# The last scatter of a routed MoE layer: residual added by TensorE in PSUM in place of VectorE in SBUF

### What is the reference?

```python
def expert_choice_moe(h, w_router, w_gate, w_up, w_down):
    ...
    y = jnp.einsum('becf,efd->becd', a, w_down) * gates[..., None].astype(h.dtype)
    return jax.vmap(lambda ib, yb: jnp.zeros((L, D), yb.dtype).at[ib.reshape(-1)].add(yb.reshape(-1, D)))(idx, y)
...
    moe = expert_choice_moe(h, w_router[l], w_gate[l], w_up[l], w_down[l])
    h = layer_norm(DEEPNORM_ALPHA * h + moe, ln3_g[l], ln3_b[l])
```

### What was edited?

A plain fp32 product of the identity with `acc` opens each PSUM bank, and the two fp32r products of the scatter accumulate on it. The adds on VectorE are gone. Statistics and normalization read the two banks. TensorE may overwrite a pair of banks when the normalization that reads it is done. The pairs are banks 6-7, 4-5 and 0-1 in place of 6-7, 0-1 and 2-3.

```diff
-        BANKS3 = (6, 0, 2)
+        BANKS3 = (6, 4, 0)
...
             for tc in range(16):
                 if tc >= 3:
-                    pe.wait_ge(s_scv, 480 + 2 * (tc - 2))
+                    pe.wait_ge(s_lnx, 48 + tc - 2)
                 for db in range(2):
+                    pe.matmul(ps[BANKS3[tc % 3] + db], ident, acc[:, tc, db * 512:(db + 1) * 512], start=True, stop=False)
                     for cc in range(2):
-                        ins = pe.matmul(ps[BANKS3[tc % 3] + db], sel15[tc][:, cc, :], cd3[:, cc, db * 512:(db + 1) * 512], start=cc == 0, stop=cc == 1)
+                        ins = pe.matmul(ps[BANKS3[tc % 3] + db], sel15[tc][:, cc, :], cd3[:, cc, db * 512:(db + 1) * 512], start=False, stop=cc == 1)
                     ins.then_inc(s_scp, 1)
...
                 if t < 16:
-                    for db in range(2):
-                        dve.wait_ge(s_scp, 480 + 2 * t + db + 1)
-                        a = acc[:, t, db * 512:(db + 1) * 512]
-                        dve.tensor_tensor(a, a, ps[BANKS3[t % 3] + db], ALU.add).then_inc(s_scv, 1)
-                    dve.wait_ge(s_scv, 480 + 2 * t + 2)
+                    dve.wait_ge(s_scp, 480 + 2 * t + 2)
                     if t >= 2:
                         dve.wait_ge(s_lnx, 48 + t - 1)
-                    stats_dve(dve, 48 + t, acc[:, t, 0:512], acc[:, t, 512:1024], s_lnv)
+                    stats_dve(dve, 48 + t, ps[BANKS3[t % 3]], ps[BANKS3[t % 3] + 1], s_lnv)
...
-                xhat_act(act, 48 + t, acc[:, t, 0:512], acc[:, t, 512:1024], z3[t % 3], s_lnn, s_lnx)
+                xhat_act(act, 48 + t, ps[BANKS3[t % 3]], ps[BANKS3[t % 3] + 1], z3[t % 3], s_lnn, s_lnx)
```

### What does the profiler show before the change?

The page is one execution under the profiler, slowest core; times in us unless marked ns, Lnnn a source line. Parts: engine busy times, 40 slices in busy tenths (PEclk is TensorE's granted clock), DMA queues, the critical chain, the costliest instruction groups (busy, mean ns, idle before and its releaser), DMA issues.

```text
span 2660.4 us, 39692 instructions; the slowest of 8 cores (2648.3 to 2660.4 us)
## 1 busy us (share of the span) xinstructions
PE 2260.7 (85%) x12151; PEld 1806.8 (68%) x12151; DVE 1375.8 (52%) x2587; ACT 897.9 (34%) x1563; POOL 467.8 (18%) x764
## 2 busy tenths in 40 slices
PE   5789999879989699997398888899998898998873
PEld 4644444437778498787387777787887777877761
DVE  5546767654885453375413444444444444444468
ACT  5357767744774544432011111111111111111113
POOL 0000000001553000001022222222222222222214
PEclk9999989969998799997589999999999999999995
DMA  6110000011111223113889999999999999999962
GB/s 213 32 35 13 13 13 9 1 35 44 33 33 55 81 80 112 48 72 105 278 251 337 334 336 337 336 333 335 338 335 338 337 337 334 335 337 335 338 206 119
DMA packets 101730, 504.91 MB, mean 190 GB/s; under 512 B 13189, under 2 KB 14234, under 8 KB 66842
## 3 DMA queue, kind: packets, MB, share of 16 engines
q0 software_dynamic: 87840, 459.68, 54.3%
q1 hardware_dynamic: 13690, 42.71, 4.8%
HBM read 483.46 MB, written 16.78 MB: 188 GB/s over the span
## 4 chain that ended last, share of the span: by engine, by line
PE 55%; DMA 18%; DVE 13%; issue 7%; ACT 5%; DVEq 1%; SPq 1%; POOL 1%; ACTq 0%; PEld 0%; PEldq 0%; POOLq 0%
DMA SR<-w_gate_up 13%; PE psum L1632 12%; PE psum L1659 5%; PE psum L374 5%; PE psum L467 5%; PE psum L1091 4%; PE psum L1645 3%; PE psum L440 3%; PE psum L454 3%; DVE acc L1758 3%; DMA RB<-w_gate_up 3%; PE psum L1608 3%; PE psum L223 1%; PE psum L1619 1%; ACT SR L546 1%
## 5 line engine op out<-in xcount | busy, mean ns | idle before, releaser
L1632 PE MATMUL psum<-RB,SR 128*128 128x256 f32 x3264 | 451.3, 293 | 43.8 <-DMA SR<-w_gate_up 42.5
L1632 PEld LDWEIGHTS psum<-RB,SR 128*128 128x128 f32 x3264 | 426.2, 199 | 77.0 <-issue 70.6
L1744 DVE TENSOR_TENSOR RB<-sgt,psum 128x256 fp32r<-128x256 f32 x256 | 107.7, 421 | 640.9 <-ACT sgt L1694 627.2
L1694 ACT ACTIVATE sgt<-psum 128x256 f32<-128x256 f32 x256 | 98.1, 383 | 885.3 <-PE psum L1632 885.2
L1758 DVE TENSOR_TENSOR acc<-acc,psum 128x512 f32<-128x512 f32 x480 | 307.2, 681 | 1.8 <-PE psum L1659 1.6
L546 ACT ACTIVATE SR<-psum 128x1024 fp32r<-128x1024 f32 x256 | 259.3, 1025 | 109.9 <-PE psum L454 93.9
L1659 PE MATMUL psum<-RB 128*128 128x512 f32 x960 | 269.7, 403 | 11.2 <-DVE RB L1751 10.3
L374 PE MATMUL psum<-RA,SR 128*128 128x512 f32 x896 | 228.5, 405 | 9.9 <-DMA SR<-w_hg 8.1
L1587 POOL DMA_DIRECT2D SR<-w_down x204 | 108.4, 531 | 728.0 <-PE psum L1645 712.4
L1645 PE MATMUL psum<-SR,RB 128*128 128x512 f32 x816 | 220.5, 392 | 0.7 <-DVE RB L1744 0.7
L579 DVE TENSOR_TENSOR zacc<-zacc,SR 128x1024 f32<-128x1024 f32 x160 | 195.9, 1224 | 30.4 <-ACT SR L546 19.2
(11 more groups left out here) (282 smaller groups left out, 3343.4 us busy)
## 6 DMA issues: line engine op xcount, KB each, us to landing
SR<-w_gate_up POOLq DMA_DIRECT2D x204, 1024.0 KB, 17.5
SR<-w_down POOLq DMA_DIRECT2D x204, 512.0 KB, 15.0
RB<-w_gate_up POOLq DMA_DIRECT2D x52, 1024.0 KB, 17.4
RB<-w_down POOLq DMA_DIRECT2D x52, 512.0 KB, 52.4
x<-x SPq DMA_DIRECT2D x16, 512.0 KB, 5.3
SR<-w_hg POOLq DMA_DIRECT2D x16, 512.0 KB, 3.9
kvw<-w_kv POOLq DMA_DIRECT2D x16, 512.0 KB, 3.7
h<-wos SPq DMA_DIRECT2D x16, 512.0 KB, 2.7
```

The costliest lines, as they stand in the source:

```text
L1632: ins = pe.matmul(ps[4 + f % 2][:, h * 256:(h + 1) * 256], wgu_b[i][:, h, j, :], xs3[ex % 2][:, j, :], start=j == 0, stop=j == 7)
L1744: dve.tensor_tensor(actT[f % 2], sgt[f % 2], ps[4 + f % 2][:, 256:512], ALU.mult).then_inc(s_hid, 1)
```

### What were the times without the change?

| what | before |
|---|---|
| time, median of three | 2666.09 us |
| the profiled execution's own time | 2661.93 us |
| its span, slowest core | 2660.4 us |
| spans of the eight cores | 2648.3 to 2660.4 us |
| busy share of PE, DVE, ACT, POOL over the span | 85%, 52%, 34%, 18% |
| first product of the last scatter | starts at 2578.61 us |
| last gain and bias on DVE | 2654.74 and 2656.07 us |
| store of one tile, issue to landing | 2.7 us, median of 16 |

### Did it help?

The kernel now needs 0.62% less time.

The changed kernel takes 2653.39 us in the median of twelve runs, where the kernel before took 2670.79 us beside it; the ratio of the two is 0.9938, with a 95% interval of 0.992 to 0.9956. On 2670.79 us that is 16.6 us less, with an interval of 11.8 to 21.4 us. The medians are over all twelve runs, while the ratio leaves out those in which the cores of one die ran at a lower clock and took over 1% longer.

A forecast was written before the change was run, and what follows sets the result against it. The prediction took VectorE to bound the tail, nearly balanced with TensorE at about 3.3 us a tile after the change. Fifteen periods saving 1.15 us each (17 us), less about 1 us for later first statistics, gave 2650 us, range 2642 to 2668.

The forecast's parts named there:

- VectorE bounds the tail: End of the kernel: VectorE busy nearly throughout a 4.47 us period; without the adds, shift to shift needs about 3.1 us.
- Reading PSUM costs the same as reading SBUF: Last scatter's statistics and normalization: reading PSUM in place of SBUF should cost about the same.
- The plain fp32 product: Two per tile on TensorE, each two instructions; a tile then takes 2.1 to 3.2 us at full clock, 4.1 to 6.1 at half.
- The full clock is granted: TensorE in the tail: busy for most of every period, so full clock was expected for most of the tail.
- TensorE and VectorE are nearly balanced at about 3.3 us: Tail at full clock: with the adds off VectorE, both engines were expected to need about 3.3 us per tile.
- fifteen periods save 1.15 us each, 17 us: Tail's tile periods: each of fifteen was expected to shorten by 1.15 us, 17 us in all.
- The sum: Whole kernel: 17 us saved over fifteen periods, first statistics about 1 us later; 16 us less, 2650 us.
- The other side: Tail: half clock stays, a tile takes TensorE 5.5 us, 1.0 us more; time about 2682 us; chance of slower 0.15.

### Why was the prediction right in time and missed a term?

The prediction said 2650 us, from 2642 to 2668; measured were 2653.39 us and a ratio of 0.9938 (0.992 to 0.9956), that is 16.6 us less than the kernel before where 16 were forecast.

The main cause of the outcome is that VectorE, which set the pace of the last scatter, no longer adds the residual: the period from one tile's statistics to the next fell from 4.47 to 3.58 us. With the two adds put back on VectorE and TensorE's identity products kept, the period was 4.47 us again and the kernel took 1.0025 times the time before (0.9999 to 1.0052).

**VectorE bounds the tail, and the adds are what stands between a shift and the next statistics.** Right. The forecast had about 3.1 us from shift to shift without the adds. It took 1.36 us off the 4.47; the rows that it named give 1.44 us from the adds' start to the next statistics (2606.53 to 2607.97), so 3.03 us. With GpSimd's bias out of the way it was 3.02 us.

**Reading PSUM costs the same as reading SBUF.** Right: the statistics of 512 columns took 0.69 us from either, and the normalization 0.78 us from PSUM against 0.81 from SBUF.

**The plain fp32 product.** The forecast bounded a tile on TensorE by 2.1 and 3.2 us at full clock. Measured on core 0, the four instructions of two identity products and the four of the scatter took 2.65 us a tile: the products of successive banks start 1.32 to 1.33 us apart in the first tiles (2574.33, 2575.73, 2577.06, 2578.38 us; the first step was 1.40). The Trainium skill gives four passes for true fp32 (FP8 and Floating Point Precision, TensorE Precision Notes). This case comes near it: two instructions a product, each 0.43 to 0.44 us, where fp32r products of the same width start 0.23 us apart (four in 1.07 us), so a product costs 3.8 to 3.9 times as much.

**The full clock is granted.** Right on core 0: 1.00 from 2585 to 2625 us, where it was 0.50 in the same part of the tail before. On cores 6 and 7 it was 0.81. The clock is not what shortened the period: with the identity products left out it was 0.50 again and the period stayed at 3.57 us. But the identity products need it, as the end of this part shows.

**The step that failed: "TensorE and VectorE are nearly balanced at about 3.3 us", so that "fifteen periods save 1.15 us each, 17 us".** VectorE and TensorE are nearly balanced, but at 3.02 us and only when GpSimd's bias is left out (TensorE busy for 19.16 of 20 us, VectorE for 18.74). In the changed kernel TensorE stands idle for 0.70 us a tile, and the period is 3.58 us in the steady part, for a reason that the forecast did not have. It asked whether normalization, bias and store fit three buffers' worth of periods, which they do: ScalarE's waits in the tail end on VectorE's shift and statistics, none on a store. It did not ask what shortening the period would bring together in time. GpSimd's bias takes 2.36 us and begins when a gain ends. At 4.47 us a tile it had ended 0.73 us before the next gain; at a shorter period it still runs when the gain comes. The gain then takes 1.78 us in place of 1.23. With GpSimd's bias left out, or cut to half of its columns so that it ended in time, the gain took 1.23 us and the period was 3.02 us. So 0.56 us of each steady period was given back, some 8 us of the tail (67.6 us against 59.8 and 59.9).

This collision has a rule in the Trainium skill (SBUF — State Buffer, Who interferes with whom): a VectorE instruction with two SBUF inputs contends with a GpSimd instruction that reads SBUF, the ports that they share are an exclusive lock, and the order of issue decides which of the two is blocked. The runs agree in both directions. The gain has two inputs in SBUF, comes second and is held. The adds, with one input in SBUF and one in PSUM, took 1.28 us for two with the bias beside them and 1.28 us for two without, among the products of the experts before the tail. The gain also lost nothing when the bias was half as long and had ended before it. That it is the second SBUF input that matters, and not the buffers themselves, is by the rule; no run here moved a buffer.

**The sum.** On core 0 the periods gave 15.1 us (67.4 less 52.3; the first ones are shorter than 3.58 us), the later first statistics took back 0.5 us where 1 was expected, and 0.5 us more went after the last statistics, where one more gain is lengthened. That makes 14.1 us of the 81.8, against 16 forecast. The measured 16.6 us has an interval of 11.8 to 21.4 us, which holds both. That the median landed so near to the forecast is more than the forecast earned: by the rows of the tail it was 2 us too hopeful, for want of the term above. On cores 5 and 6 the first statistics came later still, 4.64 and 4.78 us after the first product, where no core had needed over 2.93 us before.

**The other side, that a half clock stays and a tile takes TensorE 5.5 us.** It did not occur for whole tails. On the two cores that were granted 0.81, TensorE was busy for 38.65 and 39.16 of 40 us and the period was still 3.58 us, so there was little slack left there. At the half clock the products of one bank took 2.56 us on core 6. As an estimate from that, a tile takes TensorE 5.1 us, more than the 3.58 us of a period and more than the 4.47 us before. So the mechanism of this rival stands: by this estimate the change would lose time at the half clock. A tail at the half clock throughout was not tried.

### What carries over to other kernels?

When an operation is taken off the engine that sets the pace, work out the new period and then ask which operations of other engines, hidden so far because they ended in time, will now meet the ones that remain. Here the sum was right within 0.1 us for VectorE's own operations, and missed the pair (a two-input SBUF operation on VectorE, and an SBUF operation on GpSimd) that only the shorter period brought together. TensorE is a cheap place for an add when another engine is the slow one and the full clock is granted: on core 0 the identity products cost this tail 1.9 us once, and nothing per tile. At the half clock, by the estimate of 5.1 us on TensorE, a tile would take longer than the 4.47 us that it took with the adds.

### What did the runs show of the hardware?

- A VectorE gain (128x1024, both inputs in SBUF) that started 0.70 us before GpSimd's bias ended took 1.78 us in place of 1.23 us: it was done 1.08 us after the bias ended. GpSimd's own operation, 2.37 us before and 2.36 us after, was not lengthened.
- A plain fp32 product of 512 columns is two instructions, together 0.87 to 0.88 us at full clock, just under four times the 0.23 us of an fp32r product.
```profile
2580.00:2620.00 40.00, 38.65 (x94) 19.51 (x93) 37.69 (x69) 20.37 (x44) 25.91 (x11) 0.81 0.36 147
```
